# Hybrid decoder step: sample rows loaded earlier, three small stages merged, gathers ordered, mLSTM prompt chunks restructured

### What does this kernel compute?

```python
def dilated_sample(q, kx, vx, window, dil, n_buf):       # 3 groups: (128,1), (512,4), (2048,16)
    idx = n_buf + np.arange(T)[:, None] - dil * np.arange(window // dil + 1)[None, :]
    kg, vg = kx[:, idc], vx[:, idc]                      # kx, vx: cached rows, then the 4 new ones
    s = ein('bthd,btjhd->bthj', q, kg) * (dh ** -0.5)
    ...

def step(carry, xs):                                     # mlstm: 8 prompt chunks of 128, 4 heads of 128
    C, n, m = carry
    ...
    sc = jnp.einsum('bhtd,bhsd->bhts', qc, kc) * Dw
    num = iw[..., None] * jnp.einsum('bhed,bhtd->bhte', C, qc) + jnp.einsum('bhts,bhse->bhte', sc, vc)
    den = iw * jnp.einsum('bhd,bhtd->bht', n, qc) + jnp.sum(sc, axis=-1)
    h = num / jnp.maximum(jnp.abs(den), jnp.exp(-mt))[..., None]
    ...
    C = dec[..., None, None] * C + jnp.einsum('bhs,bhse,bhsd->bhed', wL, vc, kc)

gates = jax.nn.sigmoid(z[..., C_Q + C_KV:])              # layer 1
past_cmp = cmp_pool[page_table]                          # 8 sequences of 2048 paged rows, then compress(...)
ks, vs = gather_sel(idx)                                 # paged rows of the selected branch
```

### What does the change do?

- The cached rows of the dilated sample (24 loads) are issued by ACT inside the dilated prompt, one in each of its first 24 steps, into tiles that both blocks share; before, SP issued them at the start of the sample block.
- Both copying blocks are dissolved: the copies of layer 0's new rows are issued inside the dilated sample, and those of layer 1 and the gate moves inside `compress`, where the sigmoid of the gates is done too.
- The gathers of `compress` wait until its ten weight loads have landed, and those of the sparse sample until its seven small loads have landed.
- The mLSTM prompt is unrolled. All chunks are loaded at the start; the decay matrices of all chunks are made ahead; the query scaled by its weight is transposed as a third operand, so the state product adds into the same PSUM tile as the weighted sum; the state is kept in two buffers; transposes and scores of later chunks are issued between the steps of the present one. POOL now scales queries and values.

```diff
 # dilated_prompt, scalar
                 for t in range(TF + LAG):
                     f = t - LAG
+                    if t < GA * DEC_B:
+                        g, b = t // DEC_B, t % DEC_B
+                        rows_of = caches[g][b].rearrange("(j r) c -> j r c", r=DIL[g][1])
+                        act.dma_start(kv[g][:, b], rows_of[:, 0:kv[g].shape[2], :]).then_inc(kv_loaded[g], 16)
 # dilated_sample, sync
-                for g, (win, dil) in enumerate(DIL):
-                    n = 1 if g == 0 else DEC_T
-                    for b in range(DEC_B):
-                        sp.dma_start(kv[g][:, b], caches[g][b].rearrange("(j r) c -> j r c", r=dil)[:, 0:n, :]).then_inc(kv_loaded[g], 16)
+                for dst, src in new_rows:
+                    sp.dma_start(dst, src).then_inc(kept, 16)
 # mlstm_prompt, tensor (the new order)
+                def turn(c):
...
+                    for h in range(HB):
+                        T(psT[:, 0, h], qk[:, c, 0, h], ident)
+                        T(psT[:, 1, h], qk[:, c, 1, h], ident)
+                    pe.wait_ge(qs_ready, c + 1)
+                    for h in range(HB):
+                        last = T(psT[:, 2, h], qs[:, c, h], ident)
...
+                def total(c):
+                    pe.wait_ge(sc_ready, c + 1)
+                    if c:
+                        pe.wait_ge(C_ready, c)
+                        pe.wait_ge(h_ready, c)
+                    pe.wait_ge(v_in[c], 16)
+                    for h in range(HB):
+                        last = M(two(psN, h), sc[:, c % 2, h], va[:, c, h], start=True, stop=c == 0)
+                        if c:
+                            last = M(two(psN, h), qkT[:, c % 2, 2, h], C[:, c % 2, h], start=False, stop=True)
+                    last.then_inc(summed, 1)
+                for c in range(PT):
+                    spread(c)
+                turn(0)
+                score(0)
+                turn(1)
+                pe.wait_ge(args_ready, PT)
+                for c in range(PT):
+                    update(c)
+                    if c + 1 < PT:
+                        score(c + 1)
+                    total(c)
+                    if c + 2 < PT:
+                        turn(c + 2)
 # mlstm_prompt, vector (the new order)
+                for c in range(PT):
+                    decay(c)
+                weigh(0)
+                for c in range(PT):
+                    carry(c)
+                    if c + 1 < PT:
+                        weigh(c + 1)
+                    finish(c)
 # compress
+            @block.sync
+            def _(sp):
+                for dst, src in moves:
+                    sp.dma_start(dst, src).then_inc(moved, 16)
+                sp.wait_ge(w_loaded, 16 * 10)
+                for dst, src in new_rows:
+                    sp.dma_start(dst, src).then_inc(kept, 16)
+                sp.wait_ge(moved, 16 * len(moves))
+                for src, dst in gates:
+                    sp.dma_start(dst, src).then_inc(gates_in, 16)
...
             @block.gpsimd
             def _(pool):
+                pool.wait_ge(w_loaded, 16 * 10)
                 for b in range(DEC_B):
 # nsa_sample, gpsimd
+                pool.wait_ge(small_loaded, 16 * 7)
                 for u in range(PAIRS):
 # build
-        copy_rows(nc, "new_a", [], final, kept)
...
-        copy_rows(nc, "new_rows", moves, final_c, kept)
...
-                gate_sigmoid(nc, "gate_p", z_c[pro, OFF_GATE:IN_C].rearrange("(a p) c -> p a c", p=P), gp)
-                gate_sigmoid(nc, "gate_s", gate_rows.rearrange("(a p) c -> p a c", p=P), gs)
```

More of the change, by code:

```diff
@@ L770, with dilated_prompt @@
 OW = HA * (DA + 2)
-def dilated_prompt(nc, tag, qk, z, mask, ident, out):
+def dilated_prompt(nc, tag, qk, z, mask, ident, out, caches, kv, kv_loaded):
     SC = DA ** -0.5
@@ L1128, in mlstm_prompt @@
     V1 = DB + 1
+    SC = DB ** -0.5
+    AHEAD = 4
     with ExitStack() as ctx:
@@ L1132, in mlstm_prompt @@
         sem = Sems(nc, ctx, tag)
[L1133 to L1140, removed]
-        CT = sb("CT", [P, HB, DB])
-        ccol, iwcol, wlcol, emcol, dcol = (sb(n, [P, HB]) for n in ("ccol", "iwcol", "wlcol", "emcol", "dcol"))
@@ L1143, in mlstm_prompt @@
[L1143 to L1151, removed]
@@ L1152, in mlstm_prompt @@
-        args_ready, state_stored = sem("args_ready"), sem("state_stored")
+        qk = sb("qk", [P, PT, 2, HB, DB])
+        va, wv = sb("va", [P, PT, HB, V1]), sb("wv", [P, PT, HB, V1])
+        qs, wl = sb("qs", [P, PT, HB, DB]), sb("wl", [P, PT, HB])
+        qkT = sb("qkT", [P, 2, 3, HB, P])
+        dw, sc = sb("dw", [P, PT, HB, P]), sb("sc", [P, 2, HB, P])
+        C = sb("C", [P, 2, HB, V1])
+        r, hb = sb("r", [P, 2, HB]), sb("hb", [P, PT, HB, DB])
+        CT = sb("CT", [P, HB, DB])
@@ new lines, in mlstm_prompt @@
+        psT, psS = pb("psT", [P, 3, HB, P]), pb("psS", [P, HB, P])
+        psX = pb("psX", [P, AHEAD, 512])
+        psN, psU = psX[:, 0:2], psX[:, 2:4]
+        q_in, v_in = sem("q_in", PT), sem("v_in", PT)
+        ones_set, wl_ready, qs_ready, wv_ready = (sem(n) for n in ("ones_set", "wl_ready", "qs_ready", "wv_ready"))
+        m_spread, args_ready, dw_ready, turned, copied, scored, sc_ready = (
+            sem(n) for n in ("m_spread", "args_ready", "dw_ready", "turned", "copied", "scored", "sc_ready"))
@@ L1153, in mlstm_prompt @@
+        summed, updated, C_ready, h_ready, final, stored = (sem(n) for n in ("summed", "updated", "C_ready", "h_ready", "final", "stored"))
         two = lambda ps, h: ps[:, h // 2, (h % 2) * V1:(h % 2) * V1 + V1]
         all4 = lambda ps: ps[:, :, 0:2 * V1].rearrange("p a (b e) -> p a b e", b=2)
+        pairs = lambda ap: ap.rearrange("p (a b) e -> p a b e", b=2)
+        rows = lambda c: slice(c * P, (c + 1) * P)
         with nc.Block() as block:
@@ L1158, in _ @@
             def _(sp):
[L1159 to L1164, removed]
@@ L1165, in _ @@
-                sp.wait_ge(hb_free, PT + 2)
-                sp.wait_ge(final, 1)
-                sp.dma_start(C_out.rearrange("h e d -> e h d"), CT[:]).then_inc(state_stored, 16)
-                sp.dma_start(n_out.rearrange("h (d o) -> d h o", o=1), C[:, :, DB:V1], allow_slow_non_contiguous=True).then_inc(state_stored, 16)
-                sp.wait_ge(state_stored, 32)
+                for c in range(PT):
+                    sp.dma_start(qk[:, c].rearrange("p a h d -> p (a h d)"), z[rows(c), OFF_QB:OFF_QB + 2 * BW]).then_inc(q_in[c], 16)
+                    if c == 0:
+                        sp.wait_ge(ones_set, 1)
+                    sp.dma_start(va[:, c, :, 0:DB], z[rows(c), OFF_VB:OFF_VB + BW].rearrange("p (h d) -> p h d", h=HB)).then_inc(v_in[c], 16)
@@ new lines, in _ @@
+                for c in range(PT):
+                    sp.wait_ge(h_ready, c + 1)
+                    sp.dma_start(h_out[rows(c), :], hb[:, c].rearrange("p h d -> p (h d)")).then_inc(stored, 16)
+                sp.wait_ge(final, 1)
+                sp.dma_start(C_out.rearrange("h e d -> e h d"), CT[:]).then_inc(stored, 16)
+                sp.dma_start(n_out.rearrange("h (d o) -> d h o", o=1), C[:, PT % 2, :, DB:V1], allow_slow_non_contiguous=True).then_inc(stored, 16)
+                sp.wait_ge(stored, 16 * (PT + 2))
@@ new lines, in _ @@
+            @block.gpsimd
+            def _(pool):
+                g = nc.gpsimd
+                pool.wait_ge(wl_ready, 1)
+                for c in range(PT):
+                    pool.wait_ge(q_in[c], 16)
+                    g.tensor_tensor(qs[:, c], qk[:, c, 0], cols[:, c, 2].unsqueeze(2).to_broadcast([P, HB, DB]), ALU.mult).then_inc(qs_ready, 1)
+                    pool.wait_ge(v_in[c], 16)
+                    g.tensor_tensor(wv[:, c], va[:, c], wl[:, c].unsqueeze(2).to_broadcast([P, HB, V1]), ALU.mult).then_inc(wv_ready, 1)
@@ L1171, in _ @@
             @block.tensor
             def _(pe):
[L1173 to L1197, removed]
@@ L1198, in _, with spread @@
-                pe.wait_ge(chunk_done, PT + 2)
+                T, M = nc.tensor.transpose, nc.tensor.matmul
+                def spread(c):
+                    if c >= AHEAD:
+                        pe.wait_ge(args_ready, c - AHEAD + 1)
+                    for h in range(HB):
+                        last = M(psX[:, c % AHEAD, h * P:(h + 1) * P], rowsel[:, h], Mrow[:, rows(c)], start=True, stop=True)
+                    last.then_inc(m_spread, 1)
+                def turn(c):
+                    if c:
+                        pe.wait_ge(copied, c)
+                    pe.wait_ge(q_in[c], 16)
+                    for h in range(HB):
[4 more added lines that the diff above has]
+                        last = T(psT[:, 2, h], qs[:, c, h], ident)
+                    last.then_inc(turned, 1)
@@ new lines, in score, with update @@
+                def score(c):
+                    pe.wait_ge(copied, c + 1)
+                    if c:
+                        pe.wait_ge(sc_ready, c)
+                    for h in range(HB):
```

(158 more changed lines are left out.)

### What did one profiled run look like?

How to read it: one execution, slowest core, us unless ns; L and a number is a source line. 1 busy time by engine, 2 the same in 40 slices (tenths; PEclk the granted TensorE clock), 3 DMA queues, 4 the chain that set the end, 5 groups by cost and what they waited for, 6 DMA issues and landing times. The chain is left out here.

```text
span 4347.8 us, 59812 instructions
## 1 busy us (share of the span) xinstructions
PE 3573.9 (82%) x23823; PEld 3197.0 (74%) x23823; DVE 1637.2 (38%) x3154; ACT 909.7 (21%) x2169; POOL 1359.1 (31%) x1005
## 2 busy tenths in 40 slices
PE   3999880453689999996958699999966689999998
PEld 2999770442689999996957555665534689999997
DVE  4720055334242222233615344666633243232232
ACT  2001060114220000012103234554522121000012
POOL 2333111000443333336300023444520443334333
PEclk6999995665799999998978777999978899999999
DMA  3222247122243333222343210000022211111111
GB/s 128 89 93 88 73 119 295 36 67 90 71 129 120 109 102 112 92 90 84 133 126 108 61 30 16 16 16 16 1 100 99 81 35 42 50 42 48 43 46 59
DMA packets 311012, 342.62 MB, mean 79 GB/s; under 512 B 83808, under 2 KB 285376, under 8 KB 305236
## 3 DMA queue, kind: packets, MB, share of 16 engines
q1 hardware_dynamic: 285716, 200.48, 15.5%
q0 software_dynamic: 13648, 77.93, 5.0%
q10 hardware_dynamic: 11376, 60.45, 4.1%
HBM read 286.21 MB, written 106.92 MB: 90 GB/s over the span
## 5 line engine op out<-in xcount | busy, mean ns | idle before, releaser
L579 PE MATMUL ffn_ps<-ffn_x_hi,ffn_w_hi 128*128 128x384 f32 (+1 forms) x2112 | 687.4, 325 | 16.2 <-DVE ffn_x_lo L235 16.2
L579 PE MATMUL ffn_ps<-ffn_x_lo,ffn_w_hi 128*128 128x384 f32 (+1 forms) x2112 | 684.0, 324 | 0.0
L579 PE MATMUL ffn_ps<-ffn_x_hi,ffn_w_lo 128*128 128x384 f32 (+1 forms) x2112 | 682.9, 323 | 0.0
L424 POOL TENSOR_TENSOR ffn_w_hi<-ffn_w,ffn_zero 128x1024 fp32r<-128x1024 f32 (+2 forms) x152 | 253.7, 1669 | 910.6 <-PE ffn_ps L579 903.0
L2359 POOL TENSOR_TENSOR nsa_p_p<-nsa_p_p,nsa_p_w 128x63 f32<-128x63 f32 (+8 forms) x384 | 299.5, 807 | 522.9 <-DVE nsa_p_w L2315 511.6
L579 PEld LDWEIGHTS ffn_ps<-ffn_x_hi,ffn_w_hi 128*128 128x128 f32 x2112 | 398.3, 189 | 18.4 <-issue 18.4
L579 PEld LDWEIGHTS ffn_ps<-ffn_x_hi,ffn_w_lo 128*128 128x128 f32 x2112 | 398.4, 189 | 0.0
L579 PEld LDWEIGHTS ffn_ps<-ffn_x_lo,ffn_w_hi 128*128 128x128 f32 x2112 | 398.3, 189 | 0.0
L579 PE MATMUL ffn_ps<-ffn_h_hi,ffn_w_hi 128*128 128x384 f32 (+1 forms) x1056 | 344.8, 327 | 17.1 <-DVEq L649 17.1
L579 PE MATMUL ffn_ps<-ffn_h_hi,ffn_w_lo 128*128 128x384 f32 (+1 forms) x1056 | 343.3, 325 | 0.0
L579 PE MATMUL ffn_ps<-ffn_h_lo,ffn_w_hi 128*128 128x384 f32 (+1 forms) x1056 | 343.2, 325 | 0.0
(11 more groups left out here) (499 smaller groups left out, 6598.4 us busy)
## 6 DMA issues: line engine op xcount, KB each, us to landing
out<-in_cache_a_kv ACTq DMA_DIRECT2D x16, 2044.0 KB
ffn_w<-in_w_ffn_gate SPq DMA_DIRECT2D x44, 512.0 KB, 3.8
ffn_w<-in_w_ffn_up SPq DMA_DIRECT2D x44, 512.0 KB, 3.8
dil_s_kv<-in_cache_a_kv SPq DMA_DIRECT2D x16, 1024.0 KB, 40.6
dil_s_qb<-qk_ab POOLq DMA_DIRECT2D x24, 512.0 KB, 9.6
ffn_w<-in_w_ffn_down SPq DMA_DIRECT2D x32, 384.0 KB, 3.4
ffn_w<-in_w_ffn_down SPq DMA_DIRECT2D x32, 320.0 KB, 3.1
ab_in_w<-in_w_in_ab POOLq DMA_DIRECT2D x6, 1616.0 KB, 8.6
```

Of the source, the lines that this page charges most:

```text
L424: g.tensor_tensor(hi, raw, zero.to_broadcast([P, kc * P]), ALU.subtract)
L579: last = nc.tensor.matmul(bank(q)[:, 0:n], x[:, slot, k], y[:, k, c:c + n], start=(k == 0 and m == 0), stop=(k == kc - 1 and m == 2))
```

### How long did it take before?

| What | Value |
|---|---|
| profiled execution: its time, its span | 4349.55 us, 4347.8 us |
| PE, DVE, ACT, POOL busy, share of the span | 82%, 38%, 21%, 31% |
| first copying block: first issue; first load of the next block | 529.26 us; 535.52 us |
| dilated prompt: first load, last store issued | 535.5 us, 650.8 us |
| dilated sample: first load, last result copied from PSUM | 657.0 us, after 768.7 us |
| mLSTM prompt: first load issued, first load of the next block | 822.3 us, 959.7 us |
| second copying block: first issue; first load of `compress` | 2234.25 us; 2245.76 us |
| sparse sample: first load issued | 3201.07 us |

### Did it help?

New time over old: 0.9769, so faster.

The changed kernel takes 4245.69 us (median of 4 runs, 4235.24 to 4249.22) against 4351.78 us before; the ratio is 0.9769 with a 95% interval of 0.9745 to 0.9793. The profiled execution took 4246.77 us, its span is 4245.0 us. The time is the predicted one; the parts are not. In the rows PE is TensorE, DVE VectorE, ACT ScalarE, POOL GpSimd and SP the sync engine; PEclk is TensorE's granted clock as a share of 2.4 GHz.

What follows compares the result with a forecast made beforehand. No engine's peak binds; each stage is held by a chain of steps or awaited loads, and stages follow one another. 40 + 24 + 11 + 30 + 12 - 10 = 107 us off, about 4245 us, range 4205 to 4285 us.

Steps and rivals of the forecast that it cites:

- mLSTM, forecast 40 us: mLSTM prompt: new order hides VectorE's and ScalarE's steps under 32 matrix operations a chunk, 40 us off.
- a chunk costs about 7 us, after some 25 us of decay matrices and first transposes: mLSTM prompt: size of a chunk and of what precedes the loop if the clock rises, giving 40 us off.
- The condition set for it: mLSTM prompt: TensorE's mean granted clock, 0.63 before, rises once TensorE has few gaps.
- Dilated prompt, forecast 10 us lost: Dilated prompt: 24 issues on ACT at 0.65 us, 15.5 us in all, and 18 MB more traffic add 10 us.
- The way in which it was to end slower: Dilated prompt: at 5.4 us an issue, 24 issues hold ACT for 130 us, time about 4365 us; slower, chance 0.03.
- Dilated sample, forecast 24 us: Dilated sample: VectorE waits 10.9 us for cached rows and 18.5 us for query broadcasts; rows already there take 24 us off.
- 14 us for the pair: Dilated prompt and sample together: 24 us off in the sample against 10 us added in the prompt.
- The first copying block, forecast 11 us: Ahead of the dilated prompt: the block goes, with traffic that delays the prompt's first loads, 11 us off.
- Layer 1, forecast 24 and 6 us: Layer 1's compression: without copying block and competing loads, gathers starting later, 24 us off; 6 us for the end's gate blocks.
- Sparse sample, forecast 12 us: Sparse sample: small loads land about 14 us sooner, gathers somewhat later, 12 us off; TensorE idled 21.5 us for them.

### Why was the prediction right, and where it was not?

The forecast had the kernel 107 us faster, at 4245 us; it became 106.1 us faster, 4245.69 us. **The main cause of the outcome is the rebuilt mLSTM prompt block:** it fell from 137.5 to 75.6 us, and with the old block put back alone the kernel took 4300.99 us (ratio 0.9903 to the kernel before, against 0.9769), so 0.0134 of the time before, about 58 of the 106 us, are its own, with some 16 us either way by the intervals; the block by itself is 60.6 us longer in that kernel's trace. The rest are shorter waits in front of stages. The total was met by luck, as two misses cancelled: the mLSTM gave 22 us more than forecast, and the dilated prompt and untouched stages took back about as much.

- **mLSTM, forecast 40 us, measured 61.9.** The step that was mis-sized is "a chunk costs about 7 us, after some 25 us of decay matrices and first transposes". A chunk costs 5.5 us and what stands ahead of the loop 20.6 us; another 5.2 us came at the block's end (16.6 us from the start of the last chunk's normalised product to the next block before, 11.4 after). The condition set for it, that the clock rises once TensorE has few gaps, was met: 0.63 over the old block, 1.00 in the new loop.
- **What of it does the work.** The forecast put it on hiding the steps of DVE and ACT under TensorE, with the clock as a condition. With chunks issued in order, everything else kept, the block took 85.1 us: the look-ahead is worth 9.5 us. With the old loop kept and eight useless products a chunk put into TensorE's gap, the block took 117.3 in place of 136.2 us: in the old loop the clock alone is worth 18.9 us. What is left between these two, 32.2 us, is put down to the work taken out of the chunk (decay matrices, small copies, scalings, the product's separate copy and sum), as the clock up to the last chunk is 0.85 in both. From chunk to chunk it is 6.8 us in order and 12.1 in the filled old loop, while the first chunk's normalised product comes later (25.1 us into the block against 17.4). These steps were not taken one by one, so that split is by difference, not shown apart. The Trainium skill, "TensorE: Matmul & The Clock Gate", in its Part 1 says that the throttled clock is the default state and that "activity releases the throttle"; the filled loop agrees, 0.64 to 0.85 for work that computes nothing.
- **Dilated prompt, forecast 10 us lost, measured 17.6 us from its first transposes on (110.6 to 128.2 us).** Right that it pays; of the two reasons it named, issues and traffic, it priced the wrong one. The forecast priced 24 issues on ACT at 0.65 us; they cost 0.336 us each, and TensorE waited no longer for ACT's exponentials (3.9 us in all, against 7.2 with the rows loaded at the start of the dilated sample again). What costs is the load on the DMA engines: the stage's own small loads landed in 5.0 us (median; 11.2 at worst) in place of 2.5, and TensorE stood still three times, 14.1 us in all, and came back at half the clock (1.1 us for four transposes that take 0.6 elsewhere). With the rows loaded at the start of the sample again these waits are gone, the loads land in 2.6 us and the stage is 18.3 us shorter (129.8 to 111.5). The Trainium skill, "DMA: Bandwidth & Descriptors", section "Issuing engines are not separate DMA queues", says that transfers begun by different engines run on the same 16 DMA engines and interleave; the trace agrees in that SP's small loads slowed under ACT's large ones, 2.5 to 5.0 us. The way in which it was to end slower, ACT's queue backing up at 5.4 us an issue, did not occur: the longest issue took 0.39 us.
- **Dilated sample, forecast 24 us, measured 20.0.** DVE's wait for cached rows went (10.9 us), that for queries fell from 18.5 to 5.4 us. Against the prompt's loss little is left: with the rows loaded at the start of the sample again, prompt and sample together took 238.4 against 232.8 us on one chip, and 243.8 against 234.3 in an earlier pair of profiles, so 5.6 to 9.5 us. Even this is not firm, as the early rows' prompt varies: in the kernels with early rows but another mLSTM block (the old one, the old one with useless products, the new one with chunks in order) the pair took 235.9 to 242.9 us. The forecast had 14 us for the pair.
- **The first copying block, forecast 11 us.** The prompt's first transposes start 13.7 us sooner (546.4 to 532.7 us): 7.0 of it is the block, the rest a shorter first wait in the prompt (10.9 to 4.3 us).
- **Layer 1, forecast 24 and 6 us, measured 29.4 together** (10.7 + 18.7). TensorE's idle time ahead of the compression fell by 25.5 us, the wait for the first gather then gave 4.1 us back, the compression behind it is 1.8 us shorter, and from the last compressed values to the next stage it is 6.1 us less. How much of it is the dissolved block and how much the order of the gathers was not tried.
- **Sparse sample, forecast 12 us, measured 9.9.** The small loads' wait fell by 15.6 us; the gathers began 4.1 us later in the stage.
- **Not foreseen: the untouched stages lost 14.8 us** (2.1, 9.8 and 2.9), most in the sparse attention of the prompt, whose clock in its first half differed. That this goes with the kernel is shown by the version that loads the rows at the start of the sample again: on one chip, 755.4 against 780.7 us for this stage, and 4218.48 against 4248.84 us in all. So loading the rows early, which saved 5.6 us where it acts, left the whole kernel 30 us slower than without it. In the two profiles, 27.5 us apart, the 5.6 us are lost again by the start of that stage, and 25.3 us in it. The cause is not the early rows alone: the kernel before, which loads them late, took 770.3 us there, and early rows with the old mLSTM block 777.3. Why the clock takes the other course stays open.

### What carries over to other kernels?

In a chain of small steps like this one, look first at TensorE's granted clock: the same product took up to twice as long here (four transposes 1.1 against 0.6 us). Filling the chain's gaps won 18.9 us, taking work out of it some 32, issuing ahead 9.5. A large load moved under another stage can be paid by that stage's own small loads, so look at their time to landing, not only at the issuing engine. When an untouched stage changes its length, compare its clock stretch by stretch before any theory about data or order.

### What did the runs show of the hardware that was not expected?

- Eight products a chunk whose result is thrown away made a stage 18.9 us shorter (136.2 to 117.3 us), with the clock of the block at 0.85 in place of 0.64.
- Two kernels whose sparse attention of the prompt began at the same time and ran alike to within 0.06 us for 72 us, then went through different clocks and ended 25 us apart, and each did the same in a second profile (780.1 and 780.7 us with cached rows loaded early; 753.7 and 755.4 us with rows loaded late).
- Loads of 256 KB and 1 MB issued by ACT, one about every 5 us, doubled the landing time of SP's 64 to 128 KB loads (2.5 to 5.0 us in the median; 2.6 with the large loads moved away).
